# Modulation columns and inverse roots turned by transposition instead of by products

**Trace summary.** How to read it: one execution, slowest core, us unless ns; L and a number is a source line. 1 busy time by engine, 2 the same in 40 slices (tenths; PEclk the granted TensorE clock), 3 DMA queues, 4 the chain that set the end, 5 groups by cost and what they waited for, 6 DMA issues and landing times. The chain is left out here.

```text
span 2042.9 us, 28066 instructions
## 1 busy us (share of the span) xinstructions
PE 1650.3 (81%) x9586; PEld 894.4 (44%) x9586; DVE 535.4 (26%) x1317; ACT 406.7 (20%) x698; POOL 205.3 (10%) x265
## 2 busy tenths in 40 slices
PE   5999998999878777777776779888859877777784
PEld 3445554444444333333333545554635433333333
DVE  3154732354430000110002133533541001000102
ACT  2231241342411010101012231142321101011011
POOL 2043301000000000000001013200000000000001
PEclk8999997989989999999998788988879999999996
DMA  9823221451679999999998111111159999999993
GB/s 381 288 83 125 100 107 42 168 204 62 252 285 401 411 412 409 411 407 412 406 388 346 64 41 51 74 41 42 63 202 412 412 416 419 417 407 417 418 419 127
DMA packets 86300, 538.40 MB, mean 264 GB/s; under 512 B 12152, under 2 KB 13240, under 8 KB 26208
## 3 DMA queue, kind: packets, MB, share of 16 engines
q1 hardware_dynamic: 69312, 494.44, 59.7%
q0 software_dynamic: 9936, 30.57, 4.5%
q10 hardware_dynamic: 6992, 12.62, 1.6%
HBM read 511.33 MB, written 26.25 MB: 263 GB/s over the span
## 5 line engine op out<-in xcount | busy, mean ns | idle before, releaser
L637 PE MATMUL bank<-ring,featT 128*64 128x256 f32 (+1 forms) x2560 | 371.0, 436 | 99.6 <-DMA ring<-in_w_expert 73.3
L637 PEld LDWEIGHTS bank<-ring,featT 128*64 128x64 f32 x2560 | 176.0, 140 | 283.8 <-DMA ring<-in_w_expert 133.9
L637 PE MATMUL bank<-featT 128*64 128x512 f32 (+5 forms) x1248 | 251.3, 501 | 47.7 <-DVE featT L1987 23.6
L637 PE MATMUL bank<-hT,ring 128*128 128x512 f32 (+1 forms) x672 | 269.5, 560 | 18.6 <-issue 9.7
L1982 DVE TENSOR_TENSOR featT<-featT,bank 128x256 f32<-128x256 f32 x64 | 26.9, 421 | 857.0 <-PE bank L637 857.0
L637 PEld LDWEIGHTS bank<-hT,ring 128*128 128x128 f32 x672 | 133.0, 202 | 143.8 <-issue 127.8
L637 PEld LDWEIGHTS bank<-featT 128*64 128x64 f32 (+2 forms) x1248 | 100.6, 149 | 164.3 <-issue 72.7
L637 PE MATMUL bank<-ring,hT 128*128 128x512 f32 (+1 forms) x256 | 103.0, 556 | 0.0
L637 PE MATMUL bank<-featT,ring 128*128 128x512 f32 (+1 forms) x256 | 91.5, 505 | 4.0 <-ACTq L1168 2.2
L637 PE MATMUL bank<-scratch,featT 128*64 128x256 f32 x512 | 63.5, 391 | 38.7 <-DMA scratch<-in_w_expert 38.7
L1326 POOL TENSOR_TENSOR inv_rms<-mean_sq,minus_half 128x8 f32<-128x8 f32 x22 | 35.9, 1639 | 538.0 <-DVEq L1452 538.0
(11 more groups left out here) (242 smaller groups left out, 1672.4 us busy)
## 6 DMA issues: line engine op xcount, KB each, us to landing
ring<-in_w_expert SPq DMA_DIRECT2D x192, 1024.0 KB, 28.1
featT<-in_w_expert SPq DMA_DIRECT2D x96, 1024.0 KB, 28.6
ring<-in_w_mod SPq DMA_DIRECT2D x48, 1024.0 KB, 8.2
vtok<-in_w_expert SPq DMA_DIRECT2D x32, 1024.0 KB, 27.8
Wst<-in_w_expert SPq DMA_DIRECT2D x32, 1024.0 KB, 28.4
scratch<-in_w_expert SPq DMA_DIRECT2D x32, 1024.0 KB, 28.4
ring<-in_w_in SPq DMA_DIRECT2D x28, 1024.0 KB, 8.2
y_rows<-zeros POOLq DMA_DIRECT2D x1, 12288.0 KB, 48.8
```

The source lines that it names most:

```text
L637: return pe.matmul(out, lhsT, rhs, start=start, stop=stop, skip_group_check=True, **kw)
```

**Old kernel.**

| | us |
|---|---|
| median of three runs | 2047.26 (2042.87 to 2049.73) |
| the profiled execution | 2044.66 |
| its span in the profile | 2042.9 |
| TensorE (PE) busy, products | 1650.3 (81%) |
| TensorE weight loads (PEld), overlapping | 894.4 (44%) |
| VectorE (DVE) busy | 535.4 (26%) |
| ScalarE (ACT) busy | 406.7 (20%) |
| GpSimd (POOL) busy | 205.3 (10%) |

**Task.**

```python
mod = jnp.dot(jax.nn.silu(c), w_mod) + b_mod            # latent tokens, 6 x 1024
mod_c = jnp.dot(jax.nn.silu(c_ctx), w_mod) + b_mod      # context tokens
sh1, sc1, g1, sh2, sc2, g2 = jnp.split(mod[:, None, :], 6, axis=-1)
...
h = modulate(rms_norm(x, norm1_g), sh1, sc1)            # x * (1 + scale) + shift
p = split_columns(jnp.dot(h, w_in))
...                                                     # retention, GQA, HGRN2, differential attention
x = x + g1 * jnp.dot(jnp.concatenate([o_ret, o_gqa, o_hg, o_df], axis=-1), w_out)
h2 = modulate(rms_norm(x, norm2_g), sh2, sc2).reshape(b * t, d)
...                                                     # routed MoE, 32 experts, top 2
return rms_norm(x, final_norm_g)                        # after both layers
```

**Modification.** The modulation unit is transposed as a whole, four times 128x128, into all 512 columns of its bank. VectorE then sums the four row groups with a reduction that reads 32 of these columns, gives the bank free, and adds the bias in a second operation. In `spread`, with `heads == 1`, the product with the identity becomes a transposition of the same broadcast operand; with two heads nothing changes.

```diff
@@ mod_turn @@
                     for q in range(4):
-                        ins = mm(ps[:, 2 * q:2 * q + 2], mod_rows[:, m % 2, q * P:(q + 1) * P], mod_sel[:, :], True, True)
+                        ins = pe.transpose(ps[:, q * P:(q + 1) * P], mod_rows[:, m % 2, q * P:(q + 1) * P], IDENT)
                     end(ins, (lm, "modT", u))
@@ spread @@
                     for t in range(lo // P, 4):
+                        if heads == 1:
+                            ins = pe.transpose(ps[:, t * P:(t + 1) * P], inv_rms[:, n % 4, t, 0:1].to_broadcast([P, P]), IDENT)
+                            continue
                         for h in range(heads):
@@ mod_add @@
                     wait_full(dve, key)
-                    did(dve.tensor_tensor(modT[:, lm, 4 * u:4 * u + 4, :],
-                                          bank(key)[:, 0:8].rearrange("p (a c) -> p a c", c=2),
+                    mod_columns = modT[:, lm, 4 * u:4 * u + 4, :]
+                    quarters = bank(key)[:, :].rearrange("p (a q m) -> p a q m", a=4, q=4)[:, :, :, 0:2].rearrange("p a q m -> p a m q")
+                    did(dve.tensor_reduce(mod_columns, quarters, AX_X, ALU.add))
+                    release(key)
+                    did(dve.tensor_tensor(mod_columns, mod_columns,
                                           b_mod[:, lm, 4 * u:4 * u + 4].unsqueeze(2).to_broadcast([P, 4, 2]), ALU.add))
-                    release(key)
+                    settle()
```

**Predicted.** It took TensorE as the limit in the first layer's mixers and transfers in the expert stages. Gains of about 6.5 us less 0.5 us for VectorE gave 2041 us, range 2033 to 2048; faster by over 0.3% had 0.48.

**Outcome.** Run time stayed within half a per cent, down by 0.28%.

The kernel after takes 2040.39 us (median of 18 runs, 2036.05 to 2046.21); the kernel before took 2044.62 us in the 18 runs beside it. The ratio is 0.9972 with a 95% interval of 0.9962 to 0.9983, so it is faster by 3.5 to 7.8 us, 5.7 us in the middle. The profiled execution took 2040.33 us.

A forecast was written before the change was run, and what follows sets the result against it.

The forecast's parts named there:

- TensorE is the limit where the turns stand: From 51 to 511 us, the first layer's mixers with 14 of 24 turns: TensorE busy 0.9 or more in nearly every slice.
- A turn gives back 0.65 us, of which half to two thirds counts, 5 us: First layer's mixers: a turn falls from 1.16 to about 0.5 us; 14 could give 9 us, 5 us counted.
- The spreads on the path give 1.5 us: Both second norms, the second layer's first norm and the final one: whole-width spreads halve, giving about 1.5 us.
- VectorE's second operation costs 0.5 us: Two dependent VectorE operations replace one, some 0.25 us more a turn; 0.5 us taken off the gain.
- About 0.4 us ahead of the first projection: Turns 2 and 3, before mod_scale: about 0.4 us gained after VectorE's second step; turns 0, 1 and the spread hidden behind loads.
- The strongest way to a slower kernel: If VectorE's chain sets the pace in all mixers, 3.5 us are added, about 2050 us; slower was given 0.06.
- The expert stages gain nothing: The expert stages are kept busy by transfers, so the change gains nothing there.
- The sum: Whole kernel: gains of about 6.5 us, less 0.5 us for VectorE's second operation, giving 2041 us.

**Why the prediction was right in its sum and wrong in some of its terms.**

The kernel went from 2044.62 to 2040.39 us (ratio 0.9972, interval 0.9962 to 0.9983); 2041 us, faster, was forecast. **The main cause is the 14 modulation turns in the first layer's mixers, which hold TensorE for 8.05 us in place of 14.3: with the turns changed alone the kernel was 3.3 us faster (0.9984, interval 0.9970 to 0.9999).** With the spreads changed alone it couldn't be told from before (0.9991, 0.9973 to 1.0009; 1.8 us in the middle). Eight kernels were profiled, once each: before, after and six variants. The stretch of HGRN levels and retention, with three turns, takes 98.5 to 98.6 us in the three profiles with turns as products and 97.5 to 97.9 in the four with turns transposed once; the attention stretch, with seven turns, takes 63.8 to 64.3 us with products and 61.0 to 61.1 with transpositions and the bias in place. Of the other four turns, two lie ahead of these stretches; from the first level product to the first rotary product, with the same 10.1 us at the half clock (1.2 GHz, the lower of the two levels of TensorE's granted clock), it is 98.1 us with products and 97.4 with transpositions.

A second part of the gain, about as large in the traces, lies in the second layer. From its first mean square to the end of the kernel it takes 911.8 us in the three profiles with the spreads as products and 908.6 to 909.5 in the five with them transposed. Most of that (2.2 to 2.9 us) is in its mixers, which hold neither turns nor whole-width spreads: the same work had 60.8 to 60.9 us at the half clock with the spreads as products and 54.6 to 55.1 with them transposed. Why the clock followed the spreads is not shown, and no times of whole kernels confirm it. From the first addition of the output projection in the first layer to the second layer's first mean square the profiles vary by 6.6 us (676.8 to 683.4), which is why one profile can't divide the total.

- *TensorE is the limit where the turns stand.* Right in the stretch with the HGRN levels and retention: it is 92.4 of 98.6 us busy, turns made four times as long added all of their 3.9 us, and eight more VectorE operations a turn left it at 97.5 us. In the attention stretch it holds only in part: once the turns were short, VectorE's operations came onto the path there.
- *A turn gives back 0.65 us, of which half to two thirds counts, 5 us.* The saving was mis-sized: from a turn to the next operation it is 0.88 us before and 0.53 us after, 0.35 us at the full clock and 0.75 us at the half clock, so 5.3 us over the 14 and not 9. The busy time that it was read from (1.16 us a turn) is a mean over turns at both clock levels (0.95 to 1.05 and 1.70 to 1.85 us in the mixers), was set against transpositions at the full clock, and holds the tail of the last product, during which TensorE already works on the next job. That half or so of the saving counted was near: at equal time at the half clock (51.1 to 51.2 us) the mixers take 340.3 us before and 340.6 with products and two VectorE operations, and 337.7 us after and 337.8 with the turns changed alone, 2.6 to 2.9 us of 5.3. All of it counted in the stretch with three turns (1.1 us). The 3 us of the attention stretch hold shorter turns (7 x 0.35 = 2.5 us), a VectorE step on the path and a higher granted clock, which no run separates fully.
- *The spreads on the path give 1.5 us.* The step failed in its mechanism, though each spread is as much shorter as was said or more: 0.5 us at the second layer's second norm and the final one, 1.0 us at the second layer's first. It took for granted that a shorter step moves up all that follows. From the mean square to the block table the second layer's router takes 25.2 us in the three profiles with the spreads as products and 25.5 us in the five with them transposed, because products behind the spread moved into stretches at the half clock (mean granted clock 0.65, was 0.72; those that rank the tokens take 1.46 us, were 0.83). From the second layer's first mean square to the forget gates' sums it is 58.8 to 59.0 us with products, 58.5 to 59.0 with transpositions, and in the first layer from the second mean square to the block table 35.6 to 36.5 and 34.6 to 36.4. Of the four, only the final norm kept its 0.53 us. That the second layer is 2.3 to 3.2 us shorter all the same goes with the clock in its mixers, which the step had not foreseen.
- *VectorE's second operation costs 0.5 us.* Too low. With the bias of the 14 turns deferred to two operations the attention stretch falls from 61.0 to 58.0 us. Seven times the 0.21 us that the trace shows between reduction and next operation is 1.5 us; the rest goes with a granted clock of 0.94 in place of 0.92. Beside products two such operations (a copy and the addition; kernel at 1.0011, 0.9996 to 1.0027) cost nothing that could be measured. So the change moved the limit of that stretch from TensorE towards VectorE, which took part of its gain.
- *About 0.4 us ahead of the first projection.* Not to be shown. The first normalized product starts at 43.0 to 45.7 us in the profiles with transposed turns and at 43.6 to 45.1 us in those without, so it varies more within each kind than by what the change could give.
- *The strongest way to a slower kernel,* 2050 us, had VectorE's chain set the pace in all mixers. It doesn't in the level products, where that chain was expected to: eight more operations a turn changed nothing there. The 22.0 us of TensorE's waits for VectorE that spoke for it were read too broadly: 16.1 us of them lie in the second layer, whose mixers hold no turns, and none in the level stretch measured here. In attention VectorE would have set the pace with eight further operations a turn: that kernel took 2052.12 us.
- *The expert stages gain nothing.* Right: from the block table of the first layer to the second layer's first mean square it is 563.0 us before and 563.4 after, and 561.4 to 564.4 over all eight profiles.
- *The sum.* Its gains (0.4, 5 and 1.5 us) add up to 6.9 us and were put at about 6.5, 6 us after VectorE's part; 5.7 us was measured. That it came so near is partly luck: the turns gave less than was said, and the second layer more, in a place that was not in the sum.

Why the clock rose in the attention stretch stays open, as does why it fell ahead of it: over the mixers as a whole the time at the half clock is 51.2 us before and 51.1 after. In the attention stretch it was 0.84 in all three profiles with products and 0.92 in the two with transpositions and the bias in place; by 2 x (1 - clock) x length that is 20 us at the half clock against 10. With each turn transposed four times it was 0.97, with eight more VectorE operations a turn 0.80. "the default state is throttled, and activity releases the throttle", says the Trainium skill (TensorE: Matmul & The Clock Gate, "What's actually happening"); these two runs agree, as added TensorE work went with a higher clock and added waiting with a lower one. The Trainium skill (TensorE: Matmul & The Clock Gate, Part 4: PE-mode transpose) says that the full clock does not engage for transpositions. Here two places stand against each other: the router behind a transposed spread has the lower clock, as by that rule, and the attention stretch with 112 transpositions of turns in place of 28 the higher one. No run kept the time of TensorE's work and changed only its kind.

**What to carry to other kernels.**

Price a short group on a busy TensorE by the time to its next operation, not by its busy time, which holds a tail that overlaps what follows. When work moves from the engine that sets the pace to another, ask how far ahead that other engine is in each stretch: the same extra VectorE step was free in the level products and cost up to 3 us in attention. And where TensorE works in bursts, don't count a shorter step as a gain until the clock of the steps behind it has been seen: it took 0.3 us back in the router and gave over 2 us in the second layer's mixers.

**What the runs showed that had not been expected.**

Making 14 turns four times as long put 19.6 us of work on TensorE and lengthened the mixers by only 6.3 us and the kernel by about 4.5 us, as the time at the half clock in the mixers fell from 51.1 to 27.3 us. Added work can thus be largely paid for by a higher granted clock, and a dose of it measures the path too low. The reverse was as steady: a spread shortened by 0.53 us made the second layer's router section, from its mean square on, longer: 25.5 us at a mean clock of 0.65 in all five profiles with it, 25.2 us at 0.72 in all three without. In the same profiles the second layer's mixers, where nothing was changed, were 2.2 to 2.9 us shorter, with 5.7 to 6.3 us less at the half clock.
